# Two modulation blocks of layer 1, formed in the stage that chooses layer 0's tokens

## The diff under test

`stage_out` of layer 0 keeps one of the three blocks, two products at a time after tiles 3 to 6. The other two go into layer 0's `stage_topk`, with a ring of three buffers: SyncE issues their bias rows and their sixteen weight loads ahead of the eight expert parts, and their stores behind them. TensorE runs twelve products before the transposes of the list and four after the last flip. VectorE adds the first bias after the list is found and the second at its end. The stores are waited for in `stage_moe`, by SyncE after its last weight load. The rows live in a new buffer beside `moe_w`.

```diff
-MOD_OUT = [(1, 0), (1, 2 * D), (1, 4 * D)]
+MOD_OUT = [(1, 0)]
+MOD_TOPK = [(1, 2 * D), (1, 4 * D)]
...
     def product(self, pe, j):
         b, k = divmod(j, MOD_LOADS)
         pe.wait_ge(*self.w_in[j % self.ring].at(16 * (j // self.ring + 1)))
-        if k == 0 and b:
+        if k == 0 and b and self.banks[b] == self.banks[b - 1]:
             pe.wait_ge(*self.used.at(b))
...
 def stage_out(nc, g, I, l, need_ctx):
         def out_jobs(n):
 
-            b, i = divmod(n, 3)
-            return range(MOD_LOADS * b + 3 * i, MOD_LOADS * b + min(3 * i + 3, MOD_LOADS)) if b < len(MOD_OUT) else range(0)
+            return range(2 * n - 6, 2 * n - 4) if 3 <= n < 3 + MOD_LOADS // 2 else range(0)
...
-                    if mod and n < N and n % 3 == 2:
-                        mod.add_bias(dve, n // 3)
+                    if mod and n == 6:
+                        mod.add_bias(dve, 0)
...
 def stage_topk(nc, g, I, l, need_ctx):
+        mod = ModRows(nc, g, I, sb, MOD_TOPK, (6, 7), 3, g.late_rows, "late_stored") if l == 0 else None
             def _(sp):
                 sp.dma_start(flip[:], g.C["flip"]).then_inc(*small.up(16))
+                if mod:
+                    mod.load_bias(sp)
+                    for j in range(mod.n):
+                        mod.load(sp, j)
                 for j in range(MOE_RW):
                     load_expert_part(sp, g, I, l, j)
+                if mod:
+                    for b in range(len(MOD_TOPK)):
+                        mod.store(sp, b)
...
                 nc.vector.tensor_scalar(idf[:], idf[:], off[:, 0:1], None, ALU.add).then_inc(*found.up())
+                if mod:
+                    mod.add_bias(dve, 0)
                 dve.wait_ge(*tr.at(1))
...
                     nc.vector.tensor_copy(g.gate4[:], ps[:, 2, NE:2 * NE])
+                if mod:
+                    mod.add_bias(dve, 1)
...
             def _(pe):
+                for j in range(12 if mod else 0):
+                    mod.product(pe, j)
                 pe.wait_ge(*small.at(16))
                 pe.wait_ge(*found.at(1))
...
                 ins.then_inc(*fl.up())
+                for j in range(12, mod.n if mod else 12):
+                    mod.product(pe, j)
...
 def stage_moe(nc, g, I, l, need_ctx):
                     load_expert_part(sp, g, I, l, j)
+                if l == 0:
+                    sp.wait_ge(*sg("late_stored").at(0))
```

More of the change, by code:

```diff
@@ L56, in at @@
         return self.sem, self.base + k
-LASTING = ("var_ready", "rsqrt_done", "w_slot", "out_slot", "moe_gather", "moe_cgather", "moe_scatter", "moe_cscatter")
+LASTING = ("var_ready", "rsqrt_done", "w_slot", "out_slot", "moe_gather", "moe_cgather", "moe_scatter", "moe_cscatter", "late_stored")
 class Signals:
@@ L178, with __init__ @@
 MOD_PREP = [(0, 2 * D), (0, 4 * D)]
-MOD_OUT = [(1, 0), (1, 2 * D), (1, 4 * D)]
+MOD_OUT = [(1, 0)]
+MOD_TOPK = [(1, 2 * D), (1, 4 * D)]
 MOD_LOADS = KT
 class ModRows:
-    def __init__(self, nc, g, I, sb, blocks, bank, ring):
-        self.nc, self.g, self.I, self.blocks, self.bank, self.ring = nc, g, I, blocks, bank, ring
+    def __init__(self, nc, g, I, sb, blocks, banks, ring, rows=None, stored="stored"):
+        self.nc, self.g, self.I, self.blocks, self.banks, self.ring = nc, g, I, blocks, banks, ring
         self.n = MOD_LOADS * len(blocks)
         self.w = sb("mod_w", [P, ring, 4, 512])
-        self.bias = sb("mod_b", [P, len(blocks), 512])
+        self.bias = sb("mod_b", [P, len(blocks), 512]) if rows is None else rows
         self.rows = self.bias
@@ L193, in __init__ @@
         self.w_in, self.b_in = [sg(f"mod_in{i}") for i in range(ring)], sg("mod_bias_in")
-        self.summed, self.used, self.ready, self.stored = sg("mod_mm"), sg("mod_used"), sg("mod_ready"), sg("stored")
+        self.summed, self.used, self.ready, self.stored = sg("mod_mm"), sg("mod_used"), sg("mod_ready"), sg(stored)
     def load_bias(self, sp):
@@ L212, in product @@
         pe.wait_ge(*self.w_in[j % self.ring].at(16 * (j // self.ring + 1)))
-        if k == 0 and b:
+        if k == 0 and b and self.banks[b] == self.banks[b - 1]:
             pe.wait_ge(*self.used.at(b))
         for q in range(4):
-            ins = self.nc.tensor.matmul(self.g.ps[32 * q:32 * q + 32, self.bank, :], self.g.cond[:, k], self.w[:, j % self.ring, q],
+            ins = self.nc.tensor.matmul(self.g.ps[32 * q:32 * q + 32, self.banks[b], :], self.g.cond[:, k], self.w[:, j % self.ring, q],
                                         start=(k == 0), stop=(k == KT - 1))
@@ L223, in add_bias @@
         dve.wait_ge(*self.summed.at(MOD_LOADS * (b + 1)))
-        self.nc.vector.tensor_tensor(self.rows[:, b], self.g.ps[:, self.bank, :], self.bias[:, b], ALU.add).then_inc(*self.used.up())
+        self.nc.vector.tensor_tensor(self.rows[:, b], self.g.ps[:, self.banks[b], :], self.bias[:, b], ALU.add).then_inc(*self.used.up())
     def store(self, sp, b):
@@ L703, in stage_project_mla @@
         ones = sg("coef")
-        mod = ModRows(nc, g, I, sb, MOD_PREP, 4, 3) if l == 0 else None
+        mod = ModRows(nc, g, I, sb, MOD_PREP, (4, 4), 3) if l == 0 else None
         ZBANK, KV = (6, 7), (1, 5)
@@ L2119, in stage_out @@
         KO = W_EARLY + W_LATE
-        mod = ModRows(nc, g, I, sb, MOD_OUT, 6, 6) if l == 0 else None
+        mod = ModRows(nc, g, I, sb, MOD_OUT, [6] * len(MOD_OUT), 6) if l == 0 else None
         def out_jobs(n):
-            b, i = divmod(n, 3)
-            return range(MOD_LOADS * b + 3 * i, MOD_LOADS * b + min(3 * i + 3, MOD_LOADS)) if b < len(MOD_OUT) else range(0)
+            return range(2 * n - 6, 2 * n - 4) if 3 <= n < 3 + MOD_LOADS // 2 else range(0)
         w_in, small, x_in, chain = sg("w_slot2"), sg("small_in"), [sg(f"w_slot{i}") for i in range(2)], sg("dve_chain")
@@ L2719, in build @@
                 stage_out(nc, g, I, l, need_ctx)
-            with nc.sbuf_tensor(f"moe_w{l}", [P, MOE_RW, 4, 1024], F32) as g.moe_w:
+            with nc.sbuf_tensor(f"moe_w{l}", [P, MOE_RW, 4, 1024], F32) as g.moe_w, \
+                    nc.sbuf_tensor(f"late_rows{l}", [P, len(MOD_TOPK), 512], F32) as g.late_rows:
                 stage_topk(nc, g, I, l, need_ctx)
```

## What the kernel has to compute

```python
for l in range(DEPTH):                                   # DEPTH = 2, D_MODEL = 1024
    mod_x = (silu(c) @ w_ada[l] + b_ada[l])[:, None, :]  # w_ada[l]: 1024 x 6144
    mod_c = silu(c_ctx) @ w_ada[l] + b_ada[l]
    sh1, sc1, ga1, sh2, sc2, ga2 = split(mod_x, 6)
    ...
    z_x = modulate(rms_norm(x, g_norm1[l]), sh1, sc1) @ w_in[l]
    ...                                                  # four mixers, w_out, residual
    aff = softmax(h @ w_router + b_router)
    gate, idx = lax.top_k(aff.T, cap)                    # each of 16 experts chooses its tokens
    xe = hs[idx]
    hid = silu(xe @ w_gate) * (xe @ w_up)                # each expert: three 1024 x 1024 matrices
    ye = (hid @ w_down) * gate
    out.at[idx].add(ye)
```

## Where the time went without the edit

| what | value |
|---|---|
| median of three runs | 4301.64 us |
| the profiled execution's own time | 4307.13 us |
| its span in the trace | 4305.1 us |
| TensorE matmuls busy | 3853.5 us (90% of the span) |
| VectorE busy | 1393.0 us (32%) |
| layer 0's `stage_out`, first projection matmul to last transpose | 1171.3 to 1377.6 us |
| layer 0's `stage_topk`, first DMA issue to the common end | 1378.2 to 1420.4 us |
| HBM read, mean rate over the span | 561.07 MB, 141 GB/s |

### Profiler output for the unedited kernel

How to read it: one execution, slowest core, us unless ns; L and a number is a source line. 1 busy time by engine, 2 the same in 40 slices (tenths; PEclk the granted TensorE clock), 3 DMA queues, 4 the chain that set the end, 5 groups by cost and what they waited for, 6 DMA issues and landing times. The chain is left out here.

```text
span 4305.1 us, 59887 instructions
## 1 busy us (share of the span) xinstructions
PE 3853.5 (90%) x25486; PEld 2161.3 (50%) x25486; DVE 1393.0 (32%) x2991; ACT 844.8 (20%) x1952; POOL 419.3 (10%) x675
## 2 busy tenths in 40 slices
PE   6899999677897799999997899998697886999998
PEld 4565445476644344444443655444486542444444
DVE  2452112687634200000002453113778443101010
ACT  3342010544311000000002342011534210000000
POOL 1100000221200000000001100000232100000000
PEclk9999999788998899999998899999698997999999
DMA  6201110200174666666663001110100328888884
GB/s 230 108 1 30 56 52 1 76 13 18 65 280 192 239 250 245 244 248 249 245 239 113 24 6 30 58 45 28 58 10 12 114 91 313 304 322 303 322 302 157
DMA packets 190041, 612.73 MB, mean 142 GB/s; under 512 B 34473, under 2 KB 42921, under 8 KB 183121
## 3 DMA queue, kind: packets, MB, share of 16 engines
q1 hardware_dynamic: 169232, 542.30, 33.6%
q0 software_dynamic: 20544, 66.60, 5.2%
HBM read 561.07 MB, written 47.79 MB: 141 GB/s over the span
## 5 line engine op out<-in xcount | busy, mean ns | idle before, releaser
L2534 PE MATMUL ps<-moe_w,e_hT 128*128 128x512 f32 x1024 | 445.9, 593 | 6.1 <-ACT e_hT L2578 6.1
L2497 PE MATMUL ps<-moe_w,e_xT 128*128 128x512 f32 x1024 | 450.5, 598 | 0.8 <-ACT e_xT L2559 0.8
L2504 PE MATMUL ps<-moe_w,e_xT 128*128 128x512 f32 x1024 | 444.7, 592 | 0.0
L529 PE MATMUL ps<-hT,p_w 128*128 128x512 f32 (+1 forms) x880 | 327.1, 534 | 0.0
L2497 PEld LDWEIGHTS ps<-moe_w,e_xT 128*128 128x128 f32 x1024 | 194.7, 192 | 246.7 <-issue 245.5
L2504 PEld LDWEIGHTS ps<-moe_w,e_xT 128*128 128x128 f32 x1024 | 194.6, 190 | 244.9 <-issue 244.9
L2600 DVE TENSOR_TENSOR e_hid<-e_hid,ps 128x512 f32<-128x512 f32 x64 | 43.9, 687 | 837.9 <-PE ps L2504 837.9
L2534 PEld LDWEIGHTS ps<-moe_w,e_hT 128*128 128x128 f32 x1024 | 192.0, 190 | 239.0 <-issue 239.0
L2181 PE MATMUL ps<-M,yT 128*128 128x512 f32 x576 | 259.8, 606 | 11.1 <-DMA o_br<-in_b_router_dram 7.6
L529 PEld LDWEIGHTS ps<-hT,p_w 128*128 128x128 f32 x880 | 167.2, 190 | 159.3 <-issue 153.1
L1021 PE MATMUL ps<-M 96*128 96x512 f32 (+1 forms) x400 | 183.2, 544 | 2.9 <-PEq L727 2.1
(11 more groups left out here) (356 smaller groups left out, 5507.2 us busy)
## 6 DMA issues: line engine op xcount, KB each, us to landing
moe_w<-in_w_gate_dram SPq DMA_DIRECT2D x64, 2048.0 KB, 13.2
moe_w<-in_w_up_dram SPq DMA_DIRECT2D x64, 2048.0 KB, 10.7
moe_w<-in_w_down_dram SPq DMA_DIRECT2D x64, 2048.0 KB, 17.0
o_mod_w<-in_w_ada_dram SPq DMA_DIRECT2D x24, 1024.0 KB, 10.9
m_mod_w<-in_w_ada_dram SPq DMA_DIRECT2D x16, 1024.0 KB, 5.8
p_w<-in_w_in_dram SPq DMA_DIRECT2D x6, 2048.0 KB, 7.9
r_z<-z_rows SPq DMA_DIRECT2D x20, 512.0 KB, 3.3
z_rows<-p_zo POOLq DMA_DIRECT2D x36, 256.0 KB, 2.3
```

What stands on the lines that cost most here:

```text
L529: ins = nc.tensor.matmul(ps[:, j % NB, 0:tw], w[n % RW][:, k, m * P:(m + 1) * P], hT[:, k, t0:t0 + tw], start=(k == 0), stop=(k == KT - 1))
L2497: ins = nc.tensor.matmul(ps[:, c, :], xT[:, 4 * half + k], wp[:, k, c * 512:(c + 1) * 512], start=(half == 0 and k == 0), stop=(half == 1 ...
L2504: ins = nc.tensor.matmul(ps[:, 2 + c, :], xT[:, 4 * half + k], wp[:, k, c * 512:(c + 1) * 512], start=(half == 0 and k == 0), stop=(half = ...
L2534: ins = nc.tensor.matmul(ps[:, 6 + c, :], hT2[:, 4 * half + k], wp[:, k, c * 512:(c + 1) * 512], start=(half == 0 and k == 0), stop=(half ...
```

## Timing with the edit

The kernel now needs 0.54% more time.

The changed kernel takes 4325.42 us in the median of five runs (4319.69 to 4331.33), the kernel before 4304.38 us beside it (4297.69 to 4310.01). The ratio is 1.0054, with a 95% interval from 1.0042 to 1.0065: slower by about 23 us (18 to 28, taking 0.0042 and 0.0065 of 4304). The profiled execution took 4328.44 us, its span is 4326.4 us; before it was 4305.1 us.

What follows compares the result with a forecast made beforehand. TensorE was taken to bound the output stage, VectorE the token choice before the change, and SyncE's held issuing after it. The terms -16 + 38 gave +22 us, so 4322 us, range 4309 to 4334.

Steps and rivals of the forecast that it cites:

- Saving of 16 us in the output stage: Layer 0's output stage, bound by TensorE: sixteen of 24 products leave, saving 15 us plus perhaps 1 us at the tail.
- Twelve products end near 46 us into the stage, and the expert parts start near 50: Layer 0's token choice: loads through three buffers delay the list from 38 us; a later load waits for product 12.
- The pace estimated for a load: Modulation loads in layer 0's token choice: 3.3 us each, from DMA rate, half-clock products and turnaround through three buffers.
- Issuing the parts takes 26 to 30 us: SyncE in layer 0's token choice: the expert parts, held back by outstanding DMAs, need some 26 to 30 us.
- The stores behind them take 3 us: End of layer 0's token choice: stores after the expert parts take 3 us; SyncE ends near 80 us, not 42.
- The gather beside weights still in flight: Before layer 0's first expert: gather, 9.3 us before, now beside some 7 MB; slowing would add to +22, no size given.
- The experts run at TensorE's pace afterwards: Layer 0's experts: they run at TensorE's pace as before, with no term in the sum.
- The strongest way to the other side: Layer 0's token choice: SyncE's queue isn't held, stage ends near 53 us, weights land early: -16 + 11, 4297 us; faster 5%.

## Looking back

### Why the prediction held, and where it was off

The main cause of the slowdown: the stage that chooses layer 0's tokens ends when all engines reach its end, and the change made SyncE the last to arrive. The stage went from 42.3 to 83.9 us, against 16.9 us gained in the output stage. VectorE, the last engine to finish computing, was done 56.8 us after the stage began; SyncE kept issuing DMAs for 26.6 us more. With the eight expert weight issues alone moved behind the end, the stage took 59.5 us and the kernel 4305.4 us instead of 4325.4; with only three of the sixteen modulation loads issued (all sixteen products still ran) it took 47.2 us and the kernel 4296.7 us. The kernel before took 4302.1 us beside these two, and 4304.4 beside the 4325.4. So the slowdown needs both: sixteen loads in front, and eight parts behind them that have to be issued before the end. Without the parts 24.4 of the 41.6 us are gone, and the 17.2 that stay about cancel the 16.9 gained.

Step by step:

- *Saving of 16 us in the output stage, since TensorE is the bound there.* Held: 206.9 to 189.9 us, 16.9 us less.
- *Twelve products end near 46 us into the stage, and the expert parts start near 50.* Held: the twelfth product ended at 44.8 us (1403.86 - 1359.03), the first part was issued at 49.1. The mechanism was as forecast: the last load (issued at 1407.8) waited for the thirteenth product, which ended at 1407.7, behind the flip. A product was put at 1.9 us; eleven of these twelve took 1.91 to 1.94, at a mean granted clock of 0.54 from 1360 to 1408 us. The pace estimated for a load was 3.3 us; from the start of the first product to that of the twelfth 33.6 us passed, 3.05 us for each. That fits a ring of three: a load took 7.5 us from issue to landing in the median, and with 1.9 us for its product that makes 9.4 us for three loads, 3.1 for each. The Trainium skill says on the page DMA: Bandwidth & Descriptors, section "Anatomy of one DMA — SWDGE (gpsimd) path", that DMA engines don't wait on semaphores; a wait happens on the issuing sequencer, ahead of the dispatch. The trace agrees: one such issue takes 0.33 us in the median, the sixteen with their waits 44.8, and nothing behind them in the queue got past.
- *Issuing the parts takes 26 to 30 us.* Held: 28.4 us (25.6 before the change), the last two of the eight 15.5 us, with the DMA engines at 401 GB/s from 1408 to 1443 us.
- *The stores behind them take 3 us.* Off in size: 5.8 us for eight stores of 4 KB, on the path. The first of them, right behind the parts, took 3.37 us, the other seven 0.25 to 0.44 us each. With the parts moved behind the end, no store took over 0.29 us; with three of the sixteen loads and the parts ahead again, the first took 2.54 us. So 3 us fits the stores by themselves, and what the forecast lacked is that the parts hold the first store too. The stage so ended at 83.9 us, forecast near 80.
- *The gather beside weights still in flight was named as a risk and left out of the sum.* It was a term: 9.6 us from the stage's end to the first transposes, 6.9 before; the first gathers landed 10.4 us after issue in the median, 6.0 before. In both experiments, where weights were in flight beside it too, it was 10.2 and 10.5 us. The Trainium skill says on the same page, section "Queues, rings and completion order", that a DMA engine takes turns between the queue rows that it has work for. The trace fits that without showing the turns: from the first gather's issue to the first transposes SyncE's queue took 77.6% of the DMA engines' time and the gathers' queue 24.7%, where before the change it was 39.1% and 48.3%. No run isolated it, so that the parts slow the gather is read from the traces and not shown.
- *The experts run at TensorE's pace afterwards.* Held: 892.2 us before and after.
- *The strongest way to the other side, 4297 us: SyncE isn't held in issuing the parts, and the weights still land ahead of use.* Its first condition was false here, as the 28.4 us of issuing show, and its second all but true: with the parts issued behind the end, 10 us later still, TensorE waited 0.28 us for them.

The forecast was +22 us and 4322 us (22 us on the 4301.6 us then measured would be 4323.6). The terms as measured give +27.3 us in the traces, and the timed runs show 23 (18 to 28). That the total came so near is in part luck: the stores and the gather were short by 5.5 us together, and about 4 us of what the traces sum up to do not show in the timed medians. Single executions differ by several microseconds, the five of the changed kernel by 11.6; where the 4 us went stays open.

### What to carry to other kernels

An idle engine isn't a free place for work when its inputs come by a queue that others need: cost the move on every engine that has to reach the stage's end, the one that only issues DMAs among them. Here most of the products fitted into TensorE's wait for VectorE, while their loads, in front of a queue that was already held by its backlog, decided the time. Prefetches for the next stage needn't be issued before a common end just because there is room for them: issued 10 us later, behind the end, these cost TensorE one wait of 0.28 us, and the stage no longer waited for their issuing. They had no more room than that, so how late an issue may be has to be measured for each case.

### What the runs showed of the hardware beyond what was expected

- A backlog held a small store's issue as it held a large load's: behind the eight weight parts the first store of 4 KB took SyncE 3.37 us, and the seven after it 0.25 to 0.44 us each. With no part ahead of them the same eight took 0.22 to 0.29 us each.
- A ring of three 1 MB loads, each from the fourth on waiting for a product, kept the DMA engines at 332 GB/s over 48 us of the stage, its start included (1360 to 1408 us). Over the next 35 us, with 2 MB parts that were issued without such waits behind the last of these loads, they ran at 401 GB/s.
